# Issuing the key pages of paged attention from two engines: ScalarE takes two of four, SyncE the other two

### Which function is being tuned?

```python
k_past = cache_k[l][page_table].reshape(n_dec, -1, N_HEADS_A, 2, DK)
v_past = cache_v[l][page_table].reshape(n_dec, -1, N_HEADS_A, DV)

def diff_attn_sample(q, k_new, v_new, k_past, v_past, lam):
    ...
    s_past = jnp.einsum('bqhmd,bkhmd->bhmqk', q, k_past, preferred_element_type=jnp.float32) * scale
    ...
    p = jax.nn.softmax(jnp.concatenate([s_past, s_new], axis=-1), axis=-1)
    a = (p[:, :, 0] - lam * p[:, :, 1]).astype(v_new.dtype)
    return (jnp.einsum('bhqk,bkhe->bqhe', a[..., :n_past], v_past)
            + jnp.einsum('bhqk,bkhe->bqhe', a[..., n_past:], v_new))
```

### What does the change do?

Each load of a step's keys is now done in two halves: SyncE issues pages 0 and 1 of the four, ScalarE pages 2 and 3. ScalarE's half stands at the same place of `order` as SyncE's, and waits for the same transpose before it issues. ScalarE's pages of the first three steps are issued at the start of the stage, ahead of its exponentials of the new positions.

```diff
-        def pages(eng, cache, layout, ring, n, u, arrived):
-            for j in range(PS):
+        def pages(eng, cache, layout, ring, n, u, arrived, some=range(PS)):
+            for j in some:
...
-                    pages(sp, io["cache_k"], "o p h m d -> p (o h m d)", k_ring, n, n % K_RING, k_in)
+                    pages(sp, io["cache_k"], "o p h m d -> p (o h m d)", k_ring, n, n % K_RING, k_in, range(0, PS // 2))
...
             @block.scalar
             def _(act):
+                act.wait_ge(table_in, 16)
+
+                def load_k(n):
+                    if n >= K_RING:
+                        wait_turned(act, "turn_k", n - K_RING, H - 1)
+                    pages(act, io["cache_k"], "o p h m d -> p (o h m d)", k_ring, n, n % K_RING, k_in, range(PS // 2, PS))
+
+                for n in range(K_RING):
+                    load_k(n)
                 act.wait_ge(bias_new, 1)
...
                 for what, *where in order:
-                    if what == "keep_k" and where[1] in ACT_HEADS:
+                    if what == "load_k":
+                        load_k(*where)
+                    elif what == "keep_k" and where[1] in ACT_HEADS:
                         keep_k(*where)
```

### What did one profiled run look like?

How to read it: one execution, slowest core, us unless ns; L and a number is a source line. 1 busy time by engine, 2 the same in 40 slices (tenths; PEclk the granted TensorE clock), 3 DMA queues, 4 the chain that set the end, 5 groups by cost and what they waited for, 6 DMA issues and landing times. The chain is left out here.

```text
span 3296.6 us, 54852 instructions
## 1 busy us (share of the span) xinstructions
PE 2911.4 (88%) x17753; PEld 1487.4 (45%) x17753; DVE 1371.1 (42%) x2711; ACT 974.8 (30%) x2230; POOL 443.8 (13%) x780
## 2 busy tenths in 40 slices
PE   4999999987899999999997899739999999999940
PEld 1444444445566666666665455423333333333310
DVE  2333333325667877878876455550000000000019
ACT  0222222224456656666664011100111111111114
POOL 0000000002333322222221010000000000000015
PEclk7999999998899999999998999859999999999975
DMA  8322211109999888776764654229999576665659
GB/s 275 117 97 94 75 46 41 45 29 311 323 318 312 294 268 289 243 254 225 243 204 146 191 187 150 75 88 327 330 325 359 198 251 224 223 227 176 222 194 348
DMA packets 278810, 687.82 MB, mean 209 GB/s; under 512 B 29135, under 2 KB 30415, under 8 KB 278471
## 3 DMA queue, kind: packets, MB, share of 16 engines
q1 hardware_dynamic: 208414, 455.13, 41.4%
q0 software_dynamic: 64656, 219.07, 18.6%
q10 hardware_dynamic: 5528, 11.02, 0.9%
HBM read 604.22 MB, written 80.90 MB: 208 GB/s over the span
## 5 line engine op out<-in xcount | busy, mean ns | idle before, releaser
L472 PE MATMUL z<-w_in_sb,hT 128*128 128x512 f32 (+1 forms) x1360 | 600.2, 595 | 0.6 <-ACT hT L519 0.6
L472 PEld LDWEIGHTS z<-w_in_sb,hT 128*128 128x128 f32 (+1 forms) x1360 | 248.8, 187 | 303.5 <-issue 303.3
L938 POOL DMA_DIRECT2D v_ring<-cache_v x512 | 277.2, 541 | 769.7 <-issue 766.7
L1015 PE MATMUL ps_turned<-ident,k_ring 128*128 128x128 f32 x2048 | 305.6, 288 | 12.9 <-DVE kTs L1212 12.9
L1971 PE MATMUL e_gu<-wg,xT 128*64 128x512 f32 x1312 | 294.4, 602 | 16.5 <-DMA wg<-w_exp_gate 16.4
L1015 PEld LDWEIGHTS ps_turned<-ident,k_ring 128*128 128x128 f32 x2048 | 231.0, 145 | 167.7 <-issue 142.1
L1999 PE MATMUL e_y<-wd,ehT 128*64 128x512 f32 x1312 | 292.4, 598 | 13.7 <-DMA wd<-w_exp_down 13.7
L1113 ACT ACTIVATE kTs<-ps_turned 128x512 f32<-128x512 f32 x384 | 224.8, 599 | 244.0 <-PE ps_turned L1015 240.5
L1971 PE MATMUL e_gu<-wu,xT 128*64 128x512 f32 x1312 | 290.2, 595 | 6.1 <-DMA wu<-w_exp_up 6.1
L2042 DVE TENSOR_TENSOR hh<-e_gu,sg 128x512 f32<-128x512 f32 x41 | 28.4, 692 | 580.4 <-PE e_gu L1971 580.4
L1139 ACT ACTIVATE p_probs<-p_scores,neg_chunk_max 128x512 f32<-128x512 f32 (+3 forms) x320 | 196.8, 625 | 46.8 <-DVE neg_chunk_max L1256 46.6
(11 more groups left out here) (318 smaller groups left out, 3459.5 us busy)
## 6 DMA issues: line engine op xcount, KB each, us to landing
v_ring<-cache_v POOLq DMA_DIRECT2D x512, 256.0 KB, 4.5
k_ring<-cache_k SPq DMA_DIRECT2D x512, 256.0 KB, 4.3
wg<-w_exp_gate SPq DMA_DIRECT2D x33, 2048.0 KB, 9.9
wu<-w_exp_up SPq DMA_DIRECT2D x33, 2048.0 KB, 11.5
wd<-w_exp_down SPq DMA_DIRECT2D x33, 2048.0 KB, 9.4
scratch_y<-y SPq DMA_DIRECT2D x41, 512.0 KB, 9.1
V<-w_ada SPq DMA_DIRECT2D x10, 2048.0 KB, 8.0
w_in_sb<-w_in SPq DMA_DIRECT2D x5, 2048.0 KB, 18.5
```

The lines of the kernel that those rows point to most:

```text
L472: last = pe.matmul(z[0:R, c, :], hT[:, k, 0:R], w[:, k, c * 512:(c + 1) * 512], start=(k == 0), stop=(k == KD - 1))
L938: eng.dma_start(ring[:, u, j, :], cache[0, ds(page, 1)].rearrange(layout)).then_inc(arrived[u], 16)
L1015: last = pe.transpose(turned("turn_k", n, h)[:, j * P:(j + 1) * P], k_ring[:, n % K_RING, j, h * P:(h + 1) * P], ident[:])
```

### What were the times without the change?

| what | value |
|---|---|
| median of three runs | 3295.75 us |
| the profiled execution's own time | 3298.65 us |
| its span in the trace | 3296.6 us |
| TensorE matmuls, busy | 2911.4 us (88%) |
| ScalarE, busy | 974.8 us (30%) |
| VectorE, busy | 1371.1 us (42%) |
| key pages, SyncE's DMA issues | 512 of 256 KB, 4.3 us from issue to landing |
| value pages, GpSimd's DMA issues | 512 of 256 KB, 4.5 us from issue to landing |
| mean granted TensorE clock | 0.936 of full speed |

### Faster or slower?

New time over old: 1.0668, so slower.

With the change the kernel takes 3510.41 us (median of four; 3507.08 to 3520.76) against 3292.06 us for the kernel before: 218.35 us more, a ratio of 1.0668 with a 95% interval of 1.0639 to 1.0697. Slower, as forecast, but by 2.7 times the 80 us of the prediction.

The account below looks back on a forecast made before the run. TensorE, busy 973.74 of attention's 1055 us, was taken to set the pace. About 320 us of new ScalarE work, mostly hidden, would put 80 us on its path: 3375 us against 3292.06 us before, range 3315 to 3450 us.

Parts of the forecast that it names:

- the 80 us of the prediction: Attention, 745 to 1800 us: new ScalarE work puts 80 us on TensorE's path, estimated from ScalarE being 90% occupied.
- The page's price: Attention: one key page costs about 1.1 to 1.4 us from issue to issue, register load included, read from SyncE's queue.
- the 280 to 360 us that were forecast: Attention: 256 key pages at 1.1 to 1.4 us each, added to ScalarE's 626.51 us.
- The step that failed: Attention: of about 320 us new ScalarE work, three quarters fill idle time and three banks hide; 80 us reach TensorE.
- the sum: Attention: about 320 us of new ScalarE work, partly hidden, with 80 us on TensorE's path, making 3375 us.
- Taking work off SyncE: Attention: worth little, since SyncE waits 381.4 us for TensorE's transposes to free the ring; its issue rate isn't the limit.
- The other side of the prediction: First 300 us of attention: a second queue brings late keys sooner, wins some 25 us, 3270 us; chance of faster 0.10.

### Why the direction was right and the size wrong

**The main cause.** ScalarE's half of each load (two key pages, 125 times in the stage) begins with a wait for the fourth transpose of a step that TensorE is only then working on. Until that is done the register loads don't start, and when it is done they and the two commands take 2.12 us (median) in which ScalarE's data path mostly has nothing to do; activations that were ready stand behind them, and TensorE behind those. With the same loads and commands at the same 125 places of ScalarE's order, but for the pages of the step before, so that the wait is met a step early, the kernel took 3323.29 us and lost 29.5 us instead of 218.4. So 189 of the 218 us come from the wait being unmet ahead of the loads, and 29.5 us is what two pages a step cost on ScalarE at that place without it.

**The page's price was right.** The prediction gave a page 1.1 to 1.4 us from issue to issue, read from SyncE's queue. On ScalarE the trace has 0.70 us from the end of the transpose to the first command, and two commands in 1.44 us: 2.14 us for two pages, 268.9 us over the stage, a little under the 280 to 360 us that were forecast.

**The step that failed** was the next one: three quarters of that work would fill ScalarE's idle time and be hidden by the three PSUM banks of the transposes, so that 80 us reach TensorE. The prediction named the place, right after the fourth transpose, and yet treated ScalarE's idle time as room that is filled wherever it stands. But that idle time stood in front of other instructions, and these stayed behind the load: every one of the 125 loads shows a stop of ScalarE's data path, 362.7 us with the wait ahead, and only some 130 us of them were idle time that ScalarE had before. TensorE's waits for ScalarE rose from 30.7 to 208.6 us. The banks cover only the copies of transposes: 45.1 of the 208.6 us are TensorE's transposes waiting for such a copy; 128.1 us are waits for exponentials and 35.4 us for the copy of the values' product. The wait was in the diff and has no term in the sum. By itself it is nearly free: with the wait left in place and nothing issued the kernel lost 11.5 us. It is dear with two microseconds behind it that can't start earlier. And where the wait is met, the forecast of 80 us would have been too high, not too low: there 29.5 us were lost.

The Trainium skill describes two kinds of instruction on the page Perfetto Trace Analysis, sections "DVE / Act Engine Instruction" and "Sequencer-only Instruction": an activation is handed to a wait queue and its sequencer goes on to decode, whereas an instruction that the sequencer carries out itself holds the sequencer through its semaphore wait. The trace fits the second kind for the register load: it is listed with the sequencer's instructions and carries the wait in all 125 loads, and in the load read closely it starts at 1408.74 us, right after the transpose's end at 1408.71, and no activation starts before the second command is done at 1410.85; that it holds the sequencer is inferred from this. The 11.5 us are no measure of the first kind, since with the wait alone the added waits stand on instructions of the sequencer too. What they show is that stopping there costs little when only activations stand behind the wait.

**A second term was missing.** TensorE's mean granted clock in the stage fell from 0.96 to 0.92, and its 10013 matmuls took 1032.36 instead of 969.03 us. That is 63 of the 219 us, and the prediction had nothing for it. These 63 us are within the 189 above: with the wait met a step early the matmuls took 968.11 us at 0.97. With one page of a step on ScalarE, behind the unmet wait, TensorE was idle for 129.3 us of the stage (74.7 before) and the clock was 0.97; with the second page half a step further on, 147.8 us and 0.95; with the change, 230.2 us and 0.92. So it came with the larger idle times.

**What was right.** Taking work off SyncE brought nothing: its wait for TensorE to free the ring doubled, from 381.4 to 823.9 us. The other side of the prediction, a second queue that brings keys sooner in the first 300 us, didn't come about either: in the first 155 us, the part that its rows cover, TensorE's busy time fell from 128.26 to 108.51 us, and in neither trace did TensorE wait for a key page. Late keys are no cause: with ScalarE issuing two pages from a fixed place in the pool, without register loads, the kernel took 3349.27 us, and with ScalarE's pages issued a whole step later, 3323.29 us. The Trainium skill has it on the page DMA: Bandwidth & Descriptors, section "Issuing engines are not separate DMA queues", that issuing from several engines saves only the time of the issuing. The trace agrees as far as it goes: pages land 3.8 us (ScalarE's) and 4.7 us (SyncE's) after issue, against 4.3 us before.

**What stays open** is how the loss grows with the length of the piece behind an unmet wait. The wait with nothing behind it cost 11.5 us, two commands (0.82 us) 57.2 us, two register loads (1.03 us) 70.6 us, one whole page (1.04 us) 65.1 us, two pages (2.12 us) 218.4 us. So the second microsecond cost 153 us, more than twice the first, and the clock explains only part of this leap. The runs don't tell how much of the rest is banks that hide about a microsecond and how much is ScalarE falling behind from one step to the next.

### What carries over to other kernels?

Before DMA issues go to an engine that computes, look for the wait at their head. If it isn't met by the time the engine gets there, the register loads and commands behind it hold up everything that follows in the engine's order; put them where the wait was met long ago, here one step later for the same pages, which took the loss from 218 to 30 us. And ask first whether the queue that is to be relieved was late: SyncE's was not, and even the best of these places lost 29.5 us.

### What did the runs show of the hardware?

- A DMA issue with a page number from the table takes 1.07 us of ScalarE's stream (2.14 us for two), of which the command is 0.37 us and what stands ahead of it about 0.70 us: the register load itself 0.28 us, the rest register operations, a range check and the steps between them. None of it counts as busy time. It can run while ScalarE's data path works on earlier activations: with both pages half a step later, commands started at 1345.04 and 1346.08 us beside exponentials that ran from 1344.72 to 1346.16 us.
- TensorE's mean granted clock was lower where its gaps were largest, not where it worked more. From 1050 to 1200 us it was busy 144.73 of 150 us at a mean of 0.98 before, and 121.03 us at 0.86 after; such a mean is a mix of the two levels, 2.4 and 1.2 GHz. New idle time can thus cost more than itself: here 63 us on top of 156.
